# A streaming-encoder block on eight cores: two heads collect their outputs elsewhere, mixing begins with first halves, two norm tiles are transposed on TensorE, biases are made between chunk copies

### Which function is being tuned?

```python
xn = rms_norm(h, norm1_g)
z_a, q, c_kv, q_idx, k_idx, w_idx, gates = split(xn @ w_in)
# branch A: gelu(z_a) -> u, v; LayerNorm(v); per group a chunk-causal 128x128 mixing
y_a = u * (einsum("gpq,bnqgc->bnpgc", w_s, v) + b_s)
# branch B: per query the 256 best admissible keys by an indexer score, then attention over latents
p = softmax(where(selected, (q @ w_uk) @ c_kv.T * 128 ** -0.5, -inf))
y_b = (p @ c_kv) @ w_uv
g_a, g_b = split(sigmoid(gates))
mixed = g_a * (y_a @ w_oa) + g_b * (y_b @ w_ob)
h = h + mixed @ w_out
hn = rms_norm(h, norm2_g)
h = h + (silu(hn @ w_ff_gate) * (hn @ w_ff_up)) @ w_ff_down
out = rms_norm(h, final_g)
```

### What was edited?

There are four parts.

*A place for two heads.* A third `On8` lies at 184 KB, over `ut[1]`. Heads 12 and 14 write there (`head_place`); VectorE waits for all stores to `y_s` ahead of head 12. The load of `yaT` moves on SP from behind head 14's transpose to behind head 11's, with waits for all stores and for the even heads up to 10.

*First halves first.* The halves with `yaT` and `w_oa` of the units 0 to 3 stand ahead of their second halves; TensorE waits for the second weights and for all heads only between them. From unit 4 on nothing moves.

*Two tiles on TensorE.* The tiles 6 and 7 of norm 2 are no longer transposed by DMA but by 16 TensorE transposes each, behind FFN units 0 and 1, into the banks 6 and 7; ScalarE and VectorE copy a half each into `hnT`. Tile 7 waits for tile 6's copies, unit 2 for tile 7's.

*Biases between copies.* The row sums go to the banks 4 and 5 and stand ahead of all chunks. Three biases stand behind each of VectorE's chunk copies 5, 7, 9, 11 and 13, the sixteenth behind 15. The bias table is loaded behind the last fill store and ahead of the last mask's transpose.

```diff
-    On8 = [V(a * KB, [8, 128], BF16) for a in (50, 182)]
+    On8 = [V(a * KB, [8, 128], BF16) for a in (50, 182, 184)]
+    def head_place(h):
+        return 1 if h % 2 else 0 if h < 12 else 2
 # sp_program
             sp.dma_start(out=fill_dram(u), in_=(bounce if u < 96 else bounceb)[u % 4]).then_inc(d_fe[u % 4], 16)
+        sp.dma_start(out=Bs, in_=bsbc_d.rearrange("p (a b) -> p a b", a=16)).then_inc(d_bsb, 16)
         mask_turn(7)
         q_load(0)
-        sp.dma_start(out=Bs, in_=bsbc_d.rearrange("p (a b) -> p a b", a=16)).then_inc(d_bsb, 16)
         tile_load(0)
             turn_head(h - 1)
+            if h == 12:
+                sp.wait_ge(d_ys, 128)
+                sp.wait_ge(d_yb[0], 96)
+                sp.dma_start(out=yaT, in_=y_d.rearrange("a p n -> p a n")).then_inc(d_ya, 16)
-        sp.wait_ge(d_ys, 128)
-        sp.wait_ge(d_yb[0], 128)
-        sp.dma_start(out=yaT, in_=y_d.rearrange("a p n -> p a n")).then_inc(d_ya, 16)
         turn_head(15)
-        for T in range(8):
+        for T in range(6):
             sp.wait_ge(v_xn, 32 + T + 1)
             sp.dma_start_transpose(out=hnT[:, :, T * 128:(T + 1) * 128], in_=xn2[T % 2]).then_inc(d_hn[T % 2], 16)
 # pe_program
+        row_sums(0)
+        row_sums(1)
         for f in range(32):
             half_chunk(f)
-        row_sums(0)
-        row_sums(1)
-        for u in range(32):
+        def mix(u, k):
...
+        pe.wait_ge(d_WM[0][0], 16)
+        for u in range(4):
+            mix(u, 0)
+        pe.wait_ge(d_WM[1][0], 16)
+        pe.wait_ge(d_yb[0], 128)
+        pe.wait_ge(d_yb[1], 128)
+        for u in range(4):
+            mix(u, 1)
+        for u in range(4, 32):
             if u % 4 == 0:
                 for k in range(2):
-                    pe.wait_ge(d_WM[k][pn % 3], 16 * (pn // 3 + 1))
+                    pe.wait_ge(d_WM[k][u // 4 % 3], 16 * (u // 12 + 1))
+            pe.wait_ge(v_mx, 3 * (u - 4) + 2)
+            mix(u, 0)
+            mix(u, 1)
+        def h_transposes(T):
+            pe.wait_ge(v_xn, 32 + T + 1)
+            for half in range(2):
+                if T == 7:
+                    pe.wait_ge(a_ev if half == 0 else v_ev, 33)
+                for k in range(8):
+                    kc = half * 8 + k
+                    last = pe.transpose(out=psb[6 + half][:, k * 128:(k + 1) * 128], in_=xn2[T % 2][:, kc * 128:(kc + 1) * 128], identity=identb[:])
+                last.then_inc(p_tr, 1)
                     for k in range(2):
-                        pe.wait_ge(d_hn[k], 32 if u == 0 else 64)
+                        pe.wait_ge(d_hn[k], 32 if u == 0 else 48)
+                if u == 2:
+                    pe.wait_ge(a_ev, 34)
+                    pe.wait_ge(v_ev, 34)
...
+                if u < 2:
+                    h_transposes(6 + u)
 # act_program, FFN
+            if u < 2:
+                act.wait_ge(p_tr, 64 + 2 * u + 1)
+                act.copy(out=hnT[:, 0:8, (6 + u) * 128:(7 + u) * 128], in_=psb[6][:, 0:1024].rearrange("p (a b) -> p a b", a=8)).then_inc(a_ev, 1)
 # dve_program
+            if i == 0 and h == 12:
+                dve.wait_ge(d_ys, 128)
+        for c in range(1, 16, 2):
+            take_chunk(c)
+            for k in range(3 * (c - 5) // 2, min(16, 3 * (c - 3) // 2)):
+                if c >= 5:
+                    position_bias(k)
+                if u < 2:
+                    dve.wait_ge(p_tr, 64 + 2 * u + 2)
+                    dve.tensor_copy(out=hnT[:, 8:16, (6 + u) * 128:(7 + u) * 128], in_=psb[7][:, 0:1024].rearrange("p (a b) -> p a b", a=8)).then_inc(v_ev, 1)
```

More of the change, by code:

```diff
@@ L296, in tile_done_in @@
         return {(4 * T + 3) // 3: T for T in range(8)}.get(h)
-    pj_free = [(a_pj if e % 2 == 0 else v_pj, e // 2 + 1) for e in range(16)] + [(v_B, 1), (v_B, 2)]
+    pj_free = [(a_pj if e % 2 == 0 else v_pj, e // 2 + 1) for e in range(16)]
     chunk_bank = {c: 6 + c % 2 for c in range(16)}
@@ L399, in turn_head @@
             sp.wait_ge(v_On, 8 * (h + 1))
-            sp.dma_start_transpose(out=ybT[:, h, :].rearrange("p (a b) -> p a b", a=8), in_=On8[h % 2].rearrange("p a b -> p (a b)")).then_inc(d_yb[h % 2], 16)
+            sp.dma_start_transpose(out=ybT[:, h, :].rearrange("p (a b) -> p a b", a=8), in_=On8[head_place(h)].rearrange("p a b -> p (a b)")).then_inc(d_yb[h % 2], 16)
         for h in range(1, 16):
@@ L439, in sp_program @@
         for k in range(2):
-            sp.wait_ge(d_hn[k], 64)
+            sp.wait_ge(d_hn[k], 48)
+        sp.wait_ge(p_tr, 64 + 4)
         sp.dma_start(out=gf, in_=gfbc_d).then_inc(d_g2, 16)
@@ L648, in pe_program @@
         pe.wait_ge(a_fe, NU)
-        pe.wait_ge(v_ones, 1)
+        pe.wait_ge(v_ones, 2)
         pe.wait_ge(d_cs, 80)
@@ L660, in row_sums @@
         def row_sums(r):
-            if r == 0:
-                pe.wait_ge(v_ones, 2)
-            pe.matmul(ps[bank()][:, :], lhsT=ones, rhs=wsT[:, r * 512:(r + 1) * 512], start=True, stop=True).then_inc(p_rw, 1)
+            pe.matmul(ps[4 + r][:, :], lhsT=ones, rhs=wsT[:, r * 512:(r + 1) * 512], start=True, stop=True).then_inc(p_rw, 1)
         def piece(k):
@@ L741, in pe_program @@
         pe.wait_ge(d_ya, 16)
-        for u in range(32):
+        def mix(u, k):
             n, th = u // 2, u % 2
             pn, c = n // 2, n % 2
-            b0 = 2 * (u % 4)
             cs, tsl = slice(c * 128, (c + 1) * 128), slice(th * 512, (th + 1) * 512)
+            mm_k(ps[2 * (u % 4) + k][:, :], lambda kc: WM[k][pn % 3][:, kc, cs], lambda kc: (yaT, ybT)[k][:, kc, tsl], 16).then_inc(p_mx, 1)
+        pe.wait_ge(d_WM[0][0], 16)
[7 more added lines that the diff above has]
+        for u in range(4, 32):
             if u % 4 == 0:
                 for k in range(2):
-                    pe.wait_ge(d_WM[k][pn % 3], 16 * (pn // 3 + 1))
[L750 to L756, removed]
+                    pe.wait_ge(d_WM[k][u // 4 % 3], 16 * (u // 12 + 1))
+            pe.wait_ge(v_mx, 3 * (u - 4) + 2)
+            mix(u, 0)
+            mix(u, 1)
         def out_sum(k):
@@ L1110, in normalise, with position_bias @@
             dve.wait_ge(v_ch, ch.up())
-            dve.tensor_scalar(out=On8[h % 2][:, i, :], in0=ps[4 + B % 2][:, 0:128], scalar1=rcp[:, 0:1], scalar2=None, op0=ALU.mult).then_inc(v_On, 1)
-        for c in range(16):
-            if c % 2:
-                take_chunk(c)
+            dve.tensor_scalar(out=On8[head_place(h)][:, i, :], in0=ps[4 + B % 2][:, 0:128], scalar1=rcp[:, 0:1], scalar2=None, op0=ALU.mult).then_inc(v_On, 1)
+        def position_bias(c):
+            if c == 0:
+                dve.wait_ge(d_bsb, 16)
+                dve.wait_ge(d_c, 80)
+                dve.wait_ge(p_rw, 2)
+            last = dve.scalar_tensor_tensor(out=Bs[:, c, :], in0=ps[4 + c // 8][:, c // 2 % 4 * 128:(c // 2 % 4 + 1) * 128], scalar=bT[:, c:c + 1],
+                                            in1=Bs[:, c, :], op0=ALU.mult, op1=ALU.add)
+            if c == 15:
+                last.then_inc(v_B, 1)
+        for c in range(1, 16, 2):
[3 more added lines that the diff above has]
+                    position_bias(k)
         dve.wait_ge(a_vr, 1)
@@ L1118, in dve_program @@
         dve.wait_ge(v_ch, ch.up())
-        dve.wait_ge(d_bsb, 16)
-        dve.wait_ge(d_c, 80)
-        for r in range(2):
-            dve.wait_ge(p_rw, r + 1)
-            b = ps[6 + r]
-            for c in range(8 * r, 8 * r + 8):
-                last = dve.scalar_tensor_tensor(out=Bs[:, c, :], in0=b[:, c // 2 % 4 * 128:(c // 2 % 4 + 1) * 128], scalar=bT[:, c:c + 1],
-                                                in1=Bs[:, c, :], op0=ALU.mult, op1=ALU.add)
-            last.then_inc(v_B, 1)
-        dve.wait_ge(v_B, 2)
+        dve.wait_ge(v_B, 1)
         def centre(k):
```

4 lines of the change are left out of this document (2 added, 2 removed).

### Where does the old version spend its time?

One profiled execution on the slowest core, in us unless ns is written; L12 is line 12 of the kernel. 1 busy time (PEld: TensorE's weight loads), 2 busy tenths in 40 slices (PEclk: granted clock), 3 DMA queues, 4 the chain that ended last, 5 costly groups with the idle time before them and its releaser, 6 DMA issues.

```text
span 2849.7 us, 53157 instructions; the slowest of 8 cores (2830.1 to 2849.7 us)
## 1 busy us (share of the span) xinstructions
PE 2724.5 (96%) x18370; PEld 1410.7 (50%) x18370; DVE 1395.0 (49%) x2558; ACT 1119.9 (39%) x1990; POOL 165.2 (6%) x141
## 2 busy tenths in 40 slices
PE   4999999999999999999997999998999999999998
PEld 2554333333334458888886444443444444444443
DVE  3771476886796968888876233240021012002105
ACT  4771678777775137777786000030000000000002
POOL 1110000000000000000000000000000000000000
PEclk9999999999999999999999999999999999999999
DMA  8558267666657843343205999986727657472682
GB/s 202 187 168 149 47 105 117 116 119 117 117 86 127 167 117 72 66 89 64 39 14 100 184 164 169 151 123 94 99 39 83 79 75 103 57 95 40 83 111 118
DMA packets 349744, 302.94 MB, mean 106 GB/s; under 512 B 97072, under 2 KB 314160, under 8 KB 342192
## 3 DMA queue, kind: packets, MB, share of 16 engines
q0 software_dynamic: 215264, 147.43, 41.6%
q1 hardware_dynamic: 134224, 152.11, 19.7%
HBM read 383.49 MB, written 50.33 MB: 152 GB/s over the span
## 4 chain that ended last, share of the span: by engine, by line
PE 89%; DMA 4%; DVE 3%; issue 2%; ACT 1%; SPq 0%; DVEq 0%; POOL 0%; ACTq 0%; POOLq 0%
PE ps L106 50%; PE ps L606 15%; PE ps L718 4%; PE ps L704 4%; PE ps L686 4%; PE ps L557 4%; PE ps L620 2%; PE ps L603 2%; DMA arena<-arena 2%; PE ps L638 2%; PE ps L534 1%; DMA arena<-y_s 1%; DVE arena L1059 1%; DMA arena<-w_in 1%; DMA g_s<-arena 0%
## 5 line engine op out<-in xcount | busy, mean ns | idle before, releaser
L106 PE MATMUL ps<-arena 128*128 128x512 bf16 (+1 forms) x8256 | 1503.2, 341 | 36.7 <-DMA arena<-y_s 17.5
L106 PEld LDWEIGHTS ps<-arena 128*128 128x128 bf16 x8256 | 733.1, 98 | 776.2 <-issue 49.2
L606 PE MATMUL ps<-arena 128*128 128x512 bf16 x2048 | 462.5, 380 | 1.3 <-ACT arena L877 1.2
L1059 DVE TENSOR_SCALAR_CACHE_REDUCE arena<-arena 128x512 bf16<-128x512 f32 (+7 forms) x160 | 418.0, 2613 | 53.5 <-DMA arena<-arena 34.6
L899 ACT ACTIVATE arena<-ps,arena 128x512 bf16<-128x512 f32 x576 | 361.0, 691 | 145.8 <-PE ps L620 120.6
L931 ACT ACTIVATE arena<-ps 128x512 bf16<-128x512 f32 x576 | 338.4, 599 | 103.4 <-PE ps L704 76.8
L952 ACT ACTIVATE arena<-ps 128x512 f32<-128x512 f32 x88 | 52.5, 597 | 813.9 <-PE ps L106 813.9
L1234 DVE TENSOR_TENSOR arena<-ps,arena 128x512 bf16<-128x512 f32 x88 | 60.9, 692 | 555.1 <-PE ps L106 555.1
L606 PEld LDWEIGHTS ps<-arena 128*128 128x128 bf16 x2048 | 190.7, 98 | 245.3 <-issue 33.0
L1166 DVE TENSOR_TENSOR arena<-arena 128x512 bf16<-128x512 bf16 x576 | 233.4, 420 | 61.2 <-ACT arena L931 42.4
L718 PE MATMUL ps<-arena 128*128 128x129 bf16 x2304 | 230.3, 222 | 13.6 <-DVE arena L1166 11.8
(11 more groups left out here) (129 smaller groups left out, 1507.4 us busy)
## 6 DMA issues: line engine op xcount, KB each, us to landing
arena<-w_in POOLq DMA_DIRECT2D x22, 2048.0 KB, 23.7
arena<-x_all SPq DMA_DIRECT2D x38, 1024.0 KB, 6.1
arena<-w_ff_gate POOLq DMA_DIRECT2D x22, 1024.0 KB, 14.4
arena<-w_ff_up POOLq DMA_DIRECT2D x22, 1024.0 KB, 19.0
arena<-w_ff_down POOLq DMA_DIRECT2D x12, 1536.0 KB, 22.1
g_s<-arena SPq DMA_DIRECT2D x64, 256.0 KB, 4.7
arena<-g_s SPq DMA_DIRECT2D x64, 256.0 KB, 8.7
v_s<-arena SPq DMA_DIRECT2D x32, 256.0 KB, 3.3
```

The source lines that it names most:

```text
L106: last = pe.matmul(out, lhsT=lhsT(kc), rhs=rhs(kc), start=kc == 0, stop=kc == n - 1)
L606: mm = pe.matmul(ps[6 + u % 2][:, :], lhsT=WF[u // 8 % 2][:, kc, c * 128:(c + 1) * 128], rhs=xnT[:, kc, th * 512:(th + 1) * 512], start=kc ...
L1059: dve.tensor_scalar(out=Mtm[:, 0:nk], in0=sc[:, 0:nk], scalar1=mid[:, c], scalar2=0.0, op0=ALU.is_gt, op1=ALU.add, accum_out=cnt[:, cc]).t ...
```

### How long did it take before?

| | |
|---|---|
| runs (us) | 2849.66, 2854.96, 3305.34; median 2854.96 |
| profiled execution (us) | 2850.73, span of its slowest core, core 0: 2849.7 |
| TensorE busy | 2724.5 us, 96% of the span |
| VectorE, ScalarE, GpSimd busy | 49%, 39%, 6% |
| chain of work that ended last | TensorE 89%, DMA 4%, VectorE 3%, issue 2% |
| attention loop | about 1043 to 1553 us |
| mixing | 1571 to 1795 us |
| FFN from | 1907 us |

### Did it help?

Faster: a run takes 1.1% less time than it did.

The changed kernel took 2820.66 and 2819.5 us, the kernel before beside it 2846.85 to 2854.96; the ratio is **0.9894 [0.9878, 0.991]**, a change within 2%, a gain of some 30 us.

The account below looks back on a forecast made before the run. TensorE, busy 96% of the span, was taken as the bound, so time could come only from its pauses and low-clock stretches; 2.9 + 15.7 + 11.5 = 30.1 us off 2850.7 gave 2821, range 2812 to 2833.

Parts of the forecast that it names:

- the chain that was named: At the first PV: last chunk copy, first QK, exponential, mask multiplication, PV, together 2.9 us earlier.
- the bound of 2.3: At the first PV: upper bound on time won back from the low clock, 2.3 us, of which nothing was counted.
- (d): Mixing, unit 4: the second panel's weights, wanted at 1582.0, were taken to land at 1585, a wait of 3 us.
- the upper bound of 18.7: Mixing: the gain in us if unit 4 does not wait for the second panel's weights.
- The row chosen: Mixing: a weight pair beside steady gate loads took 25.3 us, so two pairs 50.5, landing at 1583.3.
- the lower end of the prediction: Mixing: two weight pairs at an FFN pair's 19.4 us, with no gate loads beside, take 39, landing at 1571.6, no wait.
- Rivals 1 and 2: Mixing: second panel's weights land at 1593.8, 2831.5 us, chance 0.12; head 15's transpose takes 20.7 us again, 2826.5, chance 0.09.
- rival 6: Mixing becomes bound by its weight loads at 33.9 us a pair, 38 us lost there, 2874 us; chance 0.02.
- Rival 5: All waits vanish and the clock holds: 2.3 + 3.0 + 0.5 us more gained, 2815 us; chance 0.10.
- its signs of being wrong: Whole kernel: weight loads slower than their rows, or another core slowest for a reason outside the three places.
- the three places: TensorE's waits for y_s (17.5 us), an arena transfer in the FFN (12.6) and at L718, the first PV (4.0): 34.1 us.

Follow-up runs that it names:

- the two last versions: The changed kernel with four short waits taken out, ScalarE's one-column exponential ahead of chunk 0's copy or behind chunk 6's; each ratio 0.9868 to the kernel before.

### Why the prediction came out where it did

It said 2821 and the kernel took 2820, but two errors stand behind that, of opposite sign.

**Biases.** 2.9 predicted, 3.2 measured on every core, by the chain that was named. The clock was taken as falling as far as before; there the term was mis-sized. Before, core 0 had 6.8 us at the lower level there, 2 of them in the pause itself, after only 3.4: some 0.6 us won back where nothing was counted. The stretch to the last normalisation gave 1.6 in all (505.9 to 504.3), inside the bound of 2.3. The other 1.0 is not seen to come from the change: before, core 0 paused for 1.1 us inside the loop (at 1143.1) for nothing that the profile shows, and after the change it did not. Such pauses of 0.5 to 1.2 us stand on two of the eight cores before and on four after. That of core 0 before:

```profile
PE ps L718 <- issue: 1.1, 1, 1.1
```

**Mixing.** The step that failed is (d): a wait of 3 us at unit 4 for the second panel's w_ob. There is none on any core, so core 0 gained 18.2 instead of 15.7, next to the upper bound of 18.7. The row chosen, two pairs beside steady gate loads, gave 50.5 us from the first issue to the last landing. On core 0, for which the sum was made, it took 39.0 (1525.1 to 1564.1), the lower end of the prediction, and w_ob was there some 10 us before unit 4. Its landing on core 0:

```profile
arena<-w_ob POOLq DMA_DIRECT2D x1, 1024.0 KB, 35.6
```

On the eight cores the four loads took 36.9 to 46.1. They did not run beside gates for that long: on core 5 they landed at 1544, 1552, 1561 and 1576.7, so only the last, 15.5 us behind the third, met the burst; with the gates held back it landed 31 to 34 us after its issue. Reckoned afterwards, the lower end and one pair's surcharge of 25.3 - 19.4 give 44.7, near the 45.2 to 46.1 of the later core of each pair; the earlier ones took 36.9 to 39.6. Rivals 1 and 2 fall too: head 15's transpose took 12.1 us on core 5 and 11.2 to 12.9 on all, near head 14's 10.4 of before. So does rival 6, as TensorE waits for no weight from there on. Rival 5 came half: no wait is left in mixing, but the clock still fell at the first PV.

**Two tiles.** 11.5 predicted, 11.4 measured on core 0 (6.96 + 6.86 + 21.51 to 6.91 + 7.80 + 9.25, from the last output product's addition to multiplication 2), with the wait of 1.29 behind the second run, at ScalarE's copy rather than VectorE's.

The rule of the Trainium skill (TensorE: Matmul & The Clock Gate, Part 4: PE-mode transpose) was rightly set aside here: its figure of about 275 ns stands against 58 to 66 measured. It also says that transposes do not count as work for the clock gate; in runs of 5.5 us of nothing else the clock stayed at 1.00, whereas before the change a pause of 4.0 us at the first PV let it fall on every core.

**The slowest core.** That core 0 would stay the slowest was wrong; the prediction had named this among its signs of being wrong. On core 0 the three places and the attention between them gave 3.2 + 1.6 + 18.2 + 11.4 = 34.4 us, and its start was 2.8 shorter. The slowest is now core 5, whose fill ended at 1026.4, 2.3 later than core 0's before. The start varies from one execution to the next whatever the kernel: the latest core reached that point between 1022.4 and 1026.4 in all profiles here. So 34.4 less 2.3, and 2 us of attention that core 5 took longer, is 30.1. These 2 us are two pauses in which its TensorE waited for nothing that the profile shows:

```profile
PE ps L722 <- issue: 1.1, 1, 1.1
```

```profile
PE ps L106 <- issue: 1.1, 1, 1.1
```

The number was met because 4 us more gained met 4 us of another core's lateness, and that is luck.

### What carries over to other kernels?

When a long wait is taken out, list what stands right behind it, and price each by the row whose neighbours it will have, one load at a time: here the weights landed early because their only company came at the end. An early load and a new order of the work that uses it can each be worth little alone and the sum together (9, 0 and 18 us here), so they are judged as one. For a kernel whose time is the slowest of eight cores, predict every core's stages, since the core that decides may change.

### What was not expected of the hardware?

The same pause lets the granted clock fall on some cores and not on others. The changed kernel at the start of mixing, core 1 and then core 0, each behind a wait of 1.26 to 1.27 us (slices as above):

```profile
1550.00:1551.00 1.00, 0.54 (x2) 0.28 (x3) 0.00 (x1) 0.00 (x0) 0.00 (x0) 0.62 1.08 93
1551.00:1552.00 1.00, 1.00 (x4) 0.29 (x2) 0.00 (x0) 0.00 (x0) 0.00 (x0) 0.50 1.06 118
1552.00:1553.00 1.00, 1.00 (x4) 0.31 (x3) 0.00 (x0) 0.00 (x0) 0.00 (x0) 0.50 1.35 182
1553.00:1554.00 1.00, 1.00 (x5) 0.41 (x4) 0.00 (x0) 0.00 (x0) 0.00 (x0) 0.68 1.29 159
```

```profile
1547.00:1548.00 1.00, 0.93 (x5) 0.48 (x6) 0.00 (x0) 0.00 (x0) 0.00 (x0) 1.00 1.43 178
1548.00:1549.00 1.00, 1.00 (x6) 0.42 (x5) 0.00 (x0) 0.00 (x0) 0.00 (x0) 1.00 1.20 134
```

Summed over such slices, core 1 spent 3.4 us at the lower level (1.2 GHz) and core 0 none, and mixing took 224.5 and 222.9. At the first PV the sums were 6.8 or 3.4 us before (a pause of 4.0), 3.4 on six cores and 0 on two after (2.0), and 0 on all cores of the two last versions (1.2). After a fall of 3.4 us, attention (on cores with no other pause) or mixing took 1.6 to 1.7 us longer. For a pause of this length a term of that size belongs in the range, not in the sum.
